# Sample state products split over two row groups of the array, with a fifth buffer of state tiles, in a hybrid SSD / S5 / MoE decoder step

## The edit

The 32-row product of a tile's eight sequences was two matmuls of 512 columns on the same 32 rows of the array. Now the second matmul has its operands in partitions 32 to 63, so that the two lie in different row groups. For this GpSimd writes the last chunk of `Xs` a second time, into partitions 32 to 63, and writes `Bm` in four pieces of 512 columns instead of two of 1024, the third and fourth in partitions 32 to 63. `Bm` takes 1024 columns fewer, and a fifth buffer of state tiles stands there: ScalarE's queue loads five tiles ahead of the GLU's sigmoids, and SyncE three instead of four.

```diff
@@ -38,7 +38,7 @@
 CMB_BANKS = (7, 0, 1, 5, 6, 2, 3, 7)
 LAST_BANKS = (7, 0, 1, 7, 0, 1, 7, 0)
 FIN_BANKS = ((2, 3), (4, 5), (6, 1))
-NH0 = 4
+NH0 = 5
 EPS = 1e-6
 IN_XBC, IN_DT, IN_U, IN_GATE = D, D + XBC, D + XBC + H, D + XBC + H + S5G * S5C
 TWO_PI = 6.283185307179586
@@ -147,10 +147,10 @@
         h1T = part(mix_r, 4928, 2, 512)
         hfT = part(mix_r, 5952, 2, 512)
         h0 = [part(mix_r, 6976, NBATCH, NS), part(mix_r, 8000, NBATCH, NS), part(hT_r, 1024, NBATCH, NS),
-              part(mix_r, 10048, NBATCH, NS)]
+              part(mix_r, 10048, NBATCH, NS), part(mix_r, 12096, NBATCH, NS)]
         h0T = part(mix_r, 9024, NBATCH * NS)
         yraw = part(hT_r, 2048, 2, P)
-        Bm = part(mix_r, 11072, 2, NBATCH * NS)
+        Bm = part(mix_r, 11072, 2, 512)
         h_out = part(mix_r, 9024, 8, P)
         MTs = part(mix_r, 3072, H, TS)
         MT = part(hT_r, 0, 4, TP)
@@ -420,7 +420,7 @@
                 sp.dma_start(h0[b], h0_src[hp]).then_inc(ld_h0[b], 16)
 
             for n in range(N_UNITS):
-                if U_OUTA < n < U_OUTA + 5:
+                if U_OUTA < n <= U_OUTA + KD - NH0:
                     load_states(n - U_OUTA + NH0 - 1)
                 if U_OUTA <= n < U_OUTA + 5:
                     store_states(n - U_OUTA)
@@ -549,14 +549,22 @@
                 g.tensor_tensor(Xs[0:n, i, :].rearrange("p (h d) -> p h d", d=HD),
                                 Xdt[0:n, i, :].rearrange("p (h d) -> p h d", d=HD),
                                 dte[0:n, i, :].unsqueeze(2).to_broadcast([n, H, HD]), ALU.mult).then_inc(xs_ok, 1)
+            pool.wait_ge(xs_ok, 3)
+            g.tensor_tensor(Xs[TS:2 * TS, 2, :].rearrange("p (h d) -> p h d", d=HD),
+                            Xdt[0:TS, 2, :].rearrange("p (h d) -> p h d", d=HD),
+                            dte[0:TS, 2, :].unsqueeze(2).to_broadcast([TS, H, HD]), ALU.mult).then_inc(xs_ok, 1)
+            pool.wait_ge(xs_ok, 4)
             pool.wait_ge(bt_ok, 3)
-            for gr in range(G):
-                g.tensor_tensor(Bm[0:TS, gr, :].rearrange("p (b n) -> p b n", n=NS),
-                                B_tok[0:TS, 2, gr * NS:(gr + 1) * NS].unsqueeze(1).to_broadcast([TS, NBATCH, NS]),
-                                blk[0:TS, :].unsqueeze(2).to_broadcast([TS, NBATCH, NS]), ALU.mult).then_inc(bm_ok, 1)
+            for q in range(2):
+                if q:
+                    pool.wait_ge(bm_ok, 2)
+                for gr in range(G):
+                    g.tensor_tensor(Bm[q * TS:(q + 1) * TS, gr, :].rearrange("p (b n) -> p b n", n=NS),
+                                    B_tok[0:TS, 2, gr * NS:(gr + 1) * NS].unsqueeze(1).to_broadcast([TS, 4, NS]),
+                                    blk[0:TS, 4 * q:4 * q + 4].unsqueeze(2).to_broadcast([TS, 4, NS]), ALU.mult).then_inc(bm_ok, 1)
 
             pool.wait_ge(q_yev, 4)
-            pool.wait_ge(bm_ok, 2)
+            pool.wait_ge(bm_ok, 4)
             link(g.tensor_tensor(sq_acc, zT[:, 0, :], zT[:, 0, :], ALU.mult))
             for j in range(1, 4):
                 link(g.tensor_tensor(nv, zT[:, j, :], zT[:, j, :], ALU.mult))
@@ -870,11 +878,12 @@
                 else:
                     pe.wait_ge(qs_diff, 1)
                     pe.wait_ge(acs_ok, 3)
-                    pe.wait_ge(bm_ok, 2)
-                    pe.wait_ge(xs_ok, 3)
+                    pe.wait_ge(bm_ok, 4)
+                    pe.wait_ge(xs_ok, 4)
                 gr = hp // (KD // G)
                 for q in range(2):
-                    last = mm(ps[:, 4 + q, :], Xs[0:TS, 2, hp * P:(hp + 1) * P], Bm[0:TS, gr, q * 512:(q + 1) * 512], True, True)
+                    r = slice(q * TS, (q + 1) * TS)
+                    last = mm(ps[:, 4 + q, :], Xs[r, 2, hp * P:(hp + 1) * P], Bm[r, gr, :], True, True)
                 last.then_inc(ss_ps, 1)
 
             def sample_off(hp):
@@ -937,7 +946,7 @@
                     ada(units[1])
                     ada_turn(units[0])
                 else:
-                    pe.wait_ge(xs_ok, 4)
+                    pe.wait_ge(xs_ok, 5)
                     pe.wait_ge(ada_cp, 10)
                     mm(ps[:, 6, 0:T], ones[:], sq_acc, True, True).then_inc(g0_ps, 1)
                 sample_states(2 * qd + 1)
@@ -1775,7 +1784,7 @@
             gated(6)
 
             dve.wait_ge(qs_ps, 1)
-            dve.wait_ge(bm_ok, 2)
+            dve.wait_ge(bm_ok, 4)
             tt(MTs[0:TS], ps[0:TS, 4, :].rearrange("p (h q) -> p h q", h=H),
                acs[0:TS, 2, 0:H].unsqueeze(2).to_broadcast([TS, H, TS]), ALU.subtract).then_inc(qs_diff, 1)
             dve.wait_ge(qs_diff, 1)
```

## The computation

```python
def ssd_scan(x, dt, a, bm, cm, h0):
    X = (x * dt[..., None]).reshape(b, nc, Q, G, R, P)
    a_cs = jnp.cumsum(jnp.moveaxis((dt * a).reshape(b, nc, Q, G, R), 2, -1), axis=-1)
    ...
    decay_to_end = jnp.exp(a_cs[..., -1:] - a_cs)
    chunk_states = jnp.einsum('bcsgn,bcgrs,bcsgrp->bcgrpn', Bc, decay_to_end, X)
    chunk_decay = jnp.exp(a_cs[..., -1])
    def step(h, inp):
        s, d = inp
        return h * d[..., None, None] + s, h
    h_final, h_prev = lax.scan(step, h0..., (chunk_states, chunk_decay))
    y_off = jnp.einsum('bcqgn,bcgrpn,bcgrq->bcqgrp', Cc, h_prev, jnp.exp(a_cs))
    ...
```

## The kernel as it stood

| what | value |
|---|---|
| median of three executions | 725.71 us |
| the profiled execution's own time | 725.09 us |
| its span in the profile | 723.3 us, mean granted TensorE clock 0.943 |
| busy over the span | PE 649.7 us (90%), DVE 375.3 (52%), ACT 137.4 (19%), POOL 115.9 (16%) |
| first quarter, 307.5 to 326.0 us | PE busy 18.5 of 18.5, DVE 12.9, granted clock 0.91 |
| second quarter, 326.0 to 343.2 us | PE busy 17.1 of 17.2, DVE 13.1, clock 1.00 |
| third quarter, 343.2 to 361.0 us | PE busy 17.8 of 17.8, DVE 14.2, clock 1.00 |
| fourth quarter, 361.0 to 378.5 us | PE busy 14.9 of 17.5, DVE 12.9, clock 0.90 |
| experts, 500 to 600 us | PE busy 98.8 of 100, DMA busy share 1.01, 425 GB/s |

### One profiled run, no edit

One profiled execution on the slowest core, in us unless ns is written; L12 is line 12 of the kernel. 1 busy time (PEld: TensorE's weight loads), 2 busy tenths in 40 slices (PEclk: granted clock), 3 DMA queues, 4 the chain that ended last, 5 costly groups with the idle time before them and its releaser, 6 DMA issues. The chain is left out here.

```text
span 723.3 us, 8946 instructions
## 1 busy us (share of the span) xinstructions
PE 649.7 (90%) x3371; PEld 401.4 (55%) x3371; DVE 375.3 (52%) x1018; ACT 137.4 (19%) x280; POOL 115.9 (16%) x181
## 2 busy tenths in 40 slices
PE   4989599599999989999988999839999999998994
PEld 2467478376767768666656777622344344343342
DVE  1479999587789913467775221650142243131135
ACT  3231122400100033222230000501110111110103
POOL 1000000087899403100300000000000000000000
PEclk9999799699999999999999999758999999999997
DMA  8989314102333370099938333969999999999941
GB/s 274 381 220 389 140 54 156 33 15 102 117 117 116 117 240 3 2 387 346 368 94 259 116 130 117 394 275 392 430 422 429 423 428 425 424 426 427 428 191 68
DMA packets 64382, 178.58 MB, mean 247 GB/s; under 512 B 9828, under 2 KB 27956, under 8 KB 58192
## 3 DMA queue, kind: packets, MB, share of 16 engines
q1 hardware_dynamic: 56628, 168.48, 60.7%
q10 hardware_dynamic: 6412, 4.77, 2.3%
q0 software_dynamic: 1296, 4.72, 1.7%
HBM read 170.56 MB, written 7.39 MB: 246 GB/s over the span
## 5 line engine op out<-in xcount | busy, mean ns | idle before, releaser
L595 PE MATMUL psum<-projection_region,ring 128*128 128x288 f32 x768 | 200.0, 420 | 13.5 <-ACT projection_region L1168 7.7
L595 PEld LDWEIGHTS psum<-projection_region,ring 128*128 128x128 f32 x768 | 148.6, 196 | 61.9 <-issue 20.6
L595 PE MATMUL psum<-ring,gate_region 128*64 128x512 f32 x400 | 106.8, 604 | 2.4 <-DMA mixer_region<-in_w 1.7
L1457 DVE TENSOR_TENSOR gate_region<-gate_region,psum 128x288 f32<-128x288 f32 (+1 forms) x16 | 12.0, 750 | 171.7 <-PE psum L595 149.4
L1168 ACT ACTIVATE gate_region<-psum 128x512 f32<-128x512 f32 (+2 forms) x65 | 35.8, 564 | 278.6 <-PE psum L595 170.2
L595 PE MATMUL psum<-mixer_region,gate_region 128*64 128x512 f32 x256 | 77.8, 593 | 0.0
L595 PEld LDWEIGHTS psum<-ring,gate_region 128*64 128x64 f32 x400 | 33.7, 139 | 69.6 <-issue 68.4
L1463 DVE SCALAR_TENSOR_TENSOR x_features<-psum,modulation,x_features 128x256 f32<-128x256 f32 x72 | 34.1, 473 | 29.3 <-PE psum L595 29.1
L579 POOL TENSOR_TENSOR gate_region<-group_key 128x1 f32<-128x1 f32 x8 | 1.6, 206 | 254.5 <-DVE gate_region L1989 145.3
L595 PEld LDWEIGHTS psum<-mixer_region,gate_region 128*64 128x64 f32 x256 | 24.2, 137 | 22.1 <-issue 21.7
L1457 DVE TENSOR_TENSOR projection_region<-psum,mixer_region 128x256 f32<-128x256 f32 x64 | 27.1, 423 | 17.5 <-PE psum L595 13.0
(11 more groups left out here) (248 smaller groups left out, 829.9 us busy)
## 6 DMA issues: line engine op xcount, KB each, us to landing
ring<-in_w SPq DMA_DIRECT2D x25, 2048.0 KB, 21.4
mixer_region<-in_w SPq DMA_DIRECT2D x15, 2048.0 KB, 26.1
ring<-in_w_ada SPq DMA_DIRECT2D x12, 2048.0 KB, 9.5
ring<-in_w_in SPq DMA_DIRECT2D x10, 2048.0 KB, 10.4
projection_region<-in_w SPq DMA_DIRECT2D x4, 2048.0 KB, 22.7
tok_region<-in_w SPq DMA_DIRECT2D x4, 1536.0 KB, 25.1
ring<-in_w_glu SPq DMA_DIRECT2D x2, 2048.0 KB, 8.2
ring<-in_w_out_a SPq DMA_DIRECT2D x2, 2048.0 KB, 10.2
```

Of the source, the lines that this page charges most:

```text
L595: return nc.tensor.matmul(out, lhsT, rhs, start=first, stop=last, skip_group_check=True)
L1457: return v.tensor_tensor(out, x, y, op)
```

## Timing with the edit

The edit hardly moved the run time (-0.46%).

| | before | after |
|---|---|---|
| median of 20 executions | 727.05 us | 723.92 us |
| ratio, with its 95% interval | | 0.9954, 0.9933 to 0.9974 |
| the profiled execution's own time, and its span | 725.09, 723.3 us | 723.80, 722.0 us |

By the ratio the change makes the kernel 0.46% faster, 3.3 us of 727.05; the two medians are 3.1 us apart. In what follows two distances are used. The *early stretch* runs from the start of the first GLU tile to the turn of the first state tile. The *long stretch* runs from that same start to the last adaLN tile, which TensorE takes up when both output projections are done.

The account below looks back on a forecast made before the run. The prediction took TensorE to set the pace where the change acts, VectorE close behind. Its terms, -3.3 (products) - 2.9 (last quarter) + 2.0 (fifth early load) = -4.2 us, gave 721.5 us, range 717.5 to 725.5.

Parts of the forecast that it names:

- within 1%: Whole kernel: end time within 1% of the kernel before, chance 0.80; faster by over 1% 0.15, slower 0.05.
- the three terms of the sum: Products in the first three quarters -3.3 us, last quarter -2.9, fifth early load +2.0: together -4.2 us.
- the last quarter's gain: Fourth quarter: no 2.50 us load wait or half-speed turn, VectorE's chain then limiting; 2.9 us saved, products included.
- the early load's cost: Ahead of the first sigmoid: a fifth load issue on ScalarE's queue delays everything by about 2.0 us.
- The products: State products, first three quarters: two row groups save 3.3 us, out of 6.6 us at most over eight pairs.
- The price of a pair: Two 512-column state products on two row groups cost 1.15 us instead of 1.98, by a ratio of about 0.58.
- GpSimd's extra writes: GpSimd's extra copy stays hidden: its part was done at 292.5 us, nine microseconds before VectorE's first wait on it.
- The wait for the tile: Turn of the last state tile: its 2.50 us load wait goes, as five buffers issue that load one store earlier.
- VectorE's chain then limits the last quarter: Fourth quarter: once the tile's wait is gone, VectorE sets the pace, leaving a gain of 2.9 us, products included.
- ScalarE's issue slot: Early loads: the fifth issue, about 2.0 us, holds up ScalarE's first sigmoid, for which VectorE and behind it TensorE wait.
- The gain reaches the end: After the quarters: projections, routing and expert weight loads start by this stage's end, so the 4.2 us gain reaches the end.

Follow-up runs that it names:

- the repeat: The change run once more with no edit, timed beside the kernel before: 721.86 us, ratio 0.9954 (0.9924 to 0.9984).

## Looking back

### Why the prediction was right, and where its terms were off

The forecast was 721.5 us in a range of 717.5 to 725.5 and "within 1%"; the measured time was 723.92 us, a ratio of 0.9954 to the kernel before. The direction and the three terms of the sum were right in sign. The sizes were not: the last quarter's gain was put at almost three times what it was, and the early load's cost at under two thirds. That the total still came near is in part luck: the clock, of which the sum took no account, gave 1.3 us in the first quarter and took 1.6 us behind the early loads.

**The main cause.** The kernel got faster because TensorE paces the quarters in which the samples' states are renewed (busy for 17.08 of the second quarter's 17.11 us before), and the change takes both of the things that held it there: the 32-row product of 1.98 us, now 1.13, and the wait of 2.50 us for the last state tile. In the form of the change neither part alone gained. With the row groups and four buffers the ratio was 1.0016 (0.9992 to 1.0041), as TensorE then waited 6.6 us for state tiles instead of 2.5 and ran two quarters at a granted clock of 0.90. With five buffers and the products on one row group it was 1.0049 (1.0018 to 1.0081). With both it is 0.9954. The buffer does gain by itself once its fifth load is issued after the GLU: 0.9960 (0.9930 to 0.9990), and 0.9931 (0.9899 to 0.9963) with the row groups too. These last two intervals overlap, so how the gain divides between the two parts is not shown.

**The products: 3.3 us expected of the first three quarters, 4.35 found, of it about 3.1 by the products.** The price of a pair was put at 1.15 us, by the ratio seen in the S5 inputs; the trace has 1.13. The second and third quarter, at full clock in both kernels, became 1.27 and 0.41 us shorter. These are less than the 1.7 us that two products give up, as TensorE came to wait for VectorE's modulation (0.36 us) and copy (0.63 us, in the third quarter), as said. The first quarter gained 2.67 us, from 18.49 to 15.82 between first matmuls, and its granted clock went from 0.91 to 1.00. With the row groups and four buffers it ran at 0.90 and took 17.11 us, so 1.38 us are the products' and 1.29 go with the clock. That part is luck as far as the forecast goes. It came in all four traces with both parts, and not with four buffers; why is open. GpSimd's extra writes were hidden, as forecast: they ended at 297.98 us, and VectorE came to need them at 304.64. The Trainium skill, "TensorE: Matmul & The Clock Gate", section "Measured speedup vs the span model", puts four 32-row matmuls of 512 columns in different row groups at 3.07 times the speed of one after the other. This trace has two groups only, and 1.98 / 1.13 = 1.75.

**The last quarter: 2.9 us expected, about 1.0 found.** The wait for the tile went away entirely, as said. The step that failed is "VectorE's chain then limits the last quarter". TensorE, with less to do, waited 1.28 us for ScalarE (0.43 with the longer products) and 0.71 us for VectorE. Right behind these waits its matmuls ran at half speed: a product of 1.82 us, an eight-matmul turn of 1.97 us instead of 1.09. The granted clock of the quarter fell from 0.90 to 0.75, and VectorE then waited for matmuls at the lower of TensorE's two levels, 1.2 GHz. To the next adaLN tile the quarter took 19.71 us instead of 18.65. The gain of 0.99 us shows only behind it, where the first tile of the output projection had waited 2.00 us for VectorE and now does not wait. With the longer products of one row group and five buffers the same stretch kept the full clock and took 16.45 us, and up to the matmuls behind that projection tile 24.55 us, against 25.77 with the change and 26.76 before. The faster form of the work was the slower quarter, by 1.2 us. The low clock came in all four traces with both parts, at 0.74 in three and 0.81 in one, and in neither trace of five buffers with one row group; what sets it is not shown beyond that.

**The fifth early load: 2.0 us expected, 3.2 found.** From the first GLU tile to the turn of the first state tile the kernel took 46.20 us before and 49.39 after, 49.37 in a second trace. The extra issue took about 1.6 us, near the 2.0 forecast, and all of it reached TensorE, whose wait grew from 0.42 to 1.98 us. The other 1.6 us were left out of the sum: the GLU tile behind the wait took 5.78 us instead of 4.15, the lower clock level again. This half goes with the load only loosely. With five buffers, one row group and the load after the GLU that tile took 5.84 us behind a wait of 0.41, and with the same products and the load early it ran in 4.15, but the tile before it in 7.14 instead of 5.81. The forecast's mechanism, ScalarE's issue slot, was also wrong in the main. With the load issued from SyncE instead, ScalarE's own four issues took 6.73 us instead of the 5.61 before (one of them 3.77 instead of 2.66) and the stretch stayed at 49.17 us. With the load issued after the GLU it was 46.01 us. The Trainium skill, "DMA: Bandwidth & Descriptors", section "Issuing engines are not separate DMA queues", says that starting transfers from several engines only saves the sequencer's time to start them; this trace agrees, and here it saved 0.3 us of the 1.6.

**The gain reaches the end: nearly.** From the first GLU tile to the last adaLN tile the kernel became 2.15 us shorter (3.19 lost early, 4.35 won in three quarters, 0.99 won from there on). The routing gave another 0.5 us, and the experts took back 1.4, mostly as forty matmuls of the last pair of experts ran in 10.80 us instead of 9.22 (10.80 in the repeat as well). That leaves 1.3 us between the two spans; the medians of 20 executions are 3.1 us apart. Why the medians have more than this pair of traces isn't settled. The eight traces differ by up to 4 us already ahead of the first GLU tile, where the kernels do the same work, so one pair of traces can't stand for the medians.

**Left open.** Five buffers with the products on one row group and the fifth load ahead of the GLU were slower than the kernel before (ratio 1.0049, interval 1.0018 to 1.0081), although in the trace of that kernel the way from the first GLU tile to the last adaLN tile is 0.83 us shorter. Its traced execution was the fastest of twelve, and no trace shows what the others lost.

### What to carry to other kernels

A stage paced by one engine can have a second pace just below, here the ring of state tiles with load behind store. Price a faster step together with the wait that it will run into, and expect either part alone to give little or nothing. And when work is taken from TensorE in short pieces, look at what its clock does behind the waits that this opens; here the last quarter was 1.2 us longer with the cheaper products than with the dear ones. A prefetch for a buffer that is needed 75 us later doesn't belong among transfers that something waits for now: in the traces moving it gave 3.35 us, though the intervals of the times (0.9931 against 0.9954) still overlap.

### What the runs showed of the hardware that was not expected

- Two 32-row float32 products of 512 columns with operands in partitions 0 to 31 and 32 to 63, into two PSUM banks, take 1.13 us together; on the same rows 1.98 us.
- The time of a DMA issue changes with what was issued just before it, by its own engine or by another. Of ScalarE's 512 KB loads the first two took 1.10 us together and the third 2.66. The third took 3.77 us when SyncE had put another load ahead of it.
- TensorE's granted clock often repeats in place: the fourth quarter of the change took 19.71 us, 19.70 when it was run again and 19.70 with the late load, each with a granted clock of 0.74, while one row group kept 1.00 there in both kernels that had it with five buffers. It is not fixed by the products alone: with the fifth load from SyncE the quarter took 18.04 us at 0.81.
